# Attention and gate rows: sum and row maximum by one instruction per map, score banks in three pairs

### Which function is being tuned?

```python
# block 1: 8 differential maps (two per head) and 8 of MoBA; bias is masked above the diagonal
scores = q @ k.T * scale + bias           # 256 x 256 a map, causal
probs = softmax(scores)                   # needs the row maximum
x = x + concat(y_d, y_m) @ w_out
x = x + hier_moe(rms_norm(x))
# block 2
x = x + 0.5 * swiglu(rms_norm(x))
scores = where(in_window, q @ k.T * scale, -inf)                  # 16 maps
probs = softmax(concat([scores, sink]))[..., :-1]
logw = where(causal, cum[:, None] - cum[None, :] + i[None, :], -inf)   # 8 gate maps
m_t = maximum(log_inter, max(logw))                               # and exp(logw - m_t)
x = x + merged @ w_out_2
x = x + 0.5 * swiglu(rms_norm(x))
```

### What was edited?

Adding the bias or mask and taking the row maximum become one `tensor_tensor_reduce` for each map: its elementwise result is written as before, and its maximum, begun from a given value, goes to one column. The initial value is -3e38 in block 1, the map's sink in block 2, and 0 for the gates. The separate reductions and the maxima with sink and 0 are gone. Scores go round three pairs of banks (banks 0 to 5) in place of two.

```diff
@@ -22,7 +22,7 @@
 HALVES = D // HALF
 HEAD = 64
 EPS = 1e-6
-MASKED = -1e30
+MASKED, LEAST = -1e30, -3e38
 SCALE = HEAD ** -0.5
 
 
@@ -64,6 +64,7 @@
 GATE_FIRST = 4
 PIECE = KT * HIDDEN
 STEPS = 3
+SCORE_PAIRS = 3
 KH = KT // 2
 
 
@@ -371,6 +372,10 @@
             return PS[:, 4 * (g % 2) + units_of[g].index(n), :]
 
 
+        def score_bank(t, g):
+
+            return 2 * ((8 * t + g) % SCORE_PAIRS)
+
         PT_BANKS = {(0, 0): 3, (0, 1): 6, (1, 0): 4, (1, 1): 8, (2, 0): 2, (2, 1): 4}
         PT_BASE, PT_A, PT_D, n_ps, n_a, n_d = {}, {}, {}, 0, 0, 0
         for key, banks in PT_BANKS.items():
@@ -1049,11 +1054,12 @@
             def scores(base, t, q, k, pairs):
                 n = P * (t + 1)
                 for g in range(pairs):
-                    if t > 0 or g >= 2:
-                        eng.wait_ge(score_used, base + g - 1)
+                    if t > 0 or g >= SCORE_PAIRS:
+                        eng.wait_ge(score_used, base + g + 1 - SCORE_PAIRS)
+                    bank = score_bank(t, g)
                     for m in range(2):
                         a, b = HEAD * m, HEAD * (m + 1)
-                        mm = eng.matmul(PS[:, 2 * (g % 2) + m, 0:n], q(g)[a:b, t * P:(t + 1) * P], k(g)[a:b, 0:n],
+                        mm = eng.matmul(PS[:, bank + m, 0:n], q(g)[a:b, t * P:(t + 1) * P], k(g)[a:b, 0:n],
                                         start=True, stop=True)
                     mm.then_inc(score, 1)
 
@@ -1648,21 +1654,25 @@
 
             eng.wait_ge(bias_loaded, 16)
 
+            def add_and_max(t, a, bank, add, least):
+
+                n = P * (t + 1)
+                return eng.tensor_tensor_reduce(L[t][:, a, 0:n], PS[:, bank, 0:n], add, 1.0, least, ALU.add, ALU.max,
+                                                hs[:, t, 0, a:a + 1])
+
             def masked_logits(t):
                 n = P * (t + 1)
                 for g in range(8):
                     eng.wait_ge(score, 8 * t + g + 1)
-                    b = 2 * (g % 2)
-                    if g < 4:
-                        add = bias[:, g:g + 1, SEQ - n:].broadcast_to([P, 2, n])
-                    else:
-                        add = bias[:, DIFF_HEADS + 2 * (g - 4):DIFF_HEADS + 2 * (g - 4) + 2, SEQ - n:]
-                    eng.tensor_tensor(L[t][:, 2 * g:2 * g + 2, 0:n], PS[:, b:b + 2, 0:n], add, ALU.add).then_inc(score_used, 1)
+                    b = score_bank(t, g)
+                    for m in range(2):
+                        head = g if g < 4 else DIFF_HEADS + 2 * (g - 4) + m
+                        ins = add_and_max(t, 2 * g + m, b + m, bias[:, head, SEQ - n:], LEAST)
+                    ins.then_inc(score_used, 1)
                     if g % 4 == 3:
 
                         mine = slice(2 * g - 6, 2 * g + 2)
                         eng.wait_ge(score_used, 8 * t + g + 1)
-                        link(eng.tensor_reduce(hs[:, t, 0, mine], L[t][:, mine, 0:n], AX_X, ALU.max))
                         eng.tensor_scalar(hs[:, t, 1, mine], hs[:, t, 0, mine], -1.0, None, ALU.mult).then_inc(maxed, 1)
 
             def differential_weights(t):
@@ -1991,17 +2001,17 @@
             eng.wait_ge(conv_silu, 8)
             for t in range(TILES):
                 n = P * (t + 1)
-                mask = prev_causal[:, SEQ - n:].unsqueeze(1).broadcast_to([P, 2, n])
+                mask = prev_causal[:, SEQ - n:]
                 for g in range(8):
                     eng.wait_ge(score, 16 + 8 * t + g + 1)
-                    b = 2 * (g % 2)
-                    eng.tensor_tensor(L[t][:, 2 * g:2 * g + 2, 0:n], PS[:, b:b + 2, 0:n], mask, ALU.add).then_inc(score_used, 1)
+                    b = score_bank(t, g)
+                    for m in range(2):
+                        ins = add_and_max(t, 2 * g + m, b + m, mask, sink[:, 2 * g + m:2 * g + m + 1])
+                    ins.then_inc(score_used, 1)
                     if g % 4 == 3:
 
                         mine = slice(2 * g - 6, 2 * g + 2)
                         eng.wait_ge(score_used, 16 + 8 * t + g + 1)
-                        link(eng.tensor_reduce(hs[:, t, 0, mine], L[t][:, mine, 0:n], AX_X, ALU.max))
-                        link(eng.tensor_tensor(hs[:, t, 0, mine], hs[:, t, 0, mine], sink[:, mine], ALU.max))
                         eng.tensor_scalar(hs[:, t, 1, mine], hs[:, t, 0, mine], -1.0, None, ALU.mult)
                         eng.tensor_tensor(hs[:, t, 3, mine], sink[:, mine], hs[:, t, 0, mine], ALU.subtract).then_inc(maxed, 1)
             for t in range(TILES):
@@ -2033,18 +2043,18 @@
 
             def masked_gates(t):
                 n = P * (t + 1)
-                mask = zero_causal[:, SEQ - n:].unsqueeze(1).broadcast_to([P, 2, n])
+                mask = zero_causal[:, SEQ - n:]
                 for j in range(4):
                     eng.wait_ge(ml_a, 4 * t + j + 1)
-                    eng.tensor_tensor(ML[t][:, 2 * j:2 * j + 2, 0:n], PS[:, 4 + j, :].rearrange("p (m k) -> p m k", m=2)[:, :, 0:n],
-                                      mask, ALU.add).then_inc(ml_used, 1)
+                    for m in range(2):
+                        a = 2 * j + m
+                        ins = eng.tensor_tensor_reduce(ML[t][:, a, 0:n], PS[:, 4 + j, m * SEQ:m * SEQ + n], mask, 1.0, 0.0,
+                                                       ALU.add, ALU.max, hs[:, t, 0, a:a + 1])
+                    ins.then_inc(ml_used, 1)
 
             def gate_maxima(t):
-                n = P * (t + 1)
                 eng.wait_ge(ml_used, 4 * (t + 1))
-                link(eng.tensor_reduce(hs[:, t, 0, 0:8], ML[t][:, :, 0:n], AX_X, ALU.max))
-                link(eng.tensor_scalar(hs[:, t, 0, 0:8], hs[:, t, 0, 0:8], 0.0, None, ALU.max))
-                link(eng.tensor_scalar(hs[:, t, 1, 0:8], hs[:, t, 0, 0:8], -1.0, None, ALU.mult))
+                eng.tensor_scalar(hs[:, t, 1, 0:8], hs[:, t, 0, 0:8], -1.0, None, ALU.mult)
                 eng.tensor_tensor(hs[:, t, 4, 0:8], ga[:, t, 7, 0:8], hs[:, t, 0, 0:8], ALU.add).then_inc(ml_max, 1)
 
             attention_weights(0)
```

### What did one profiled run look like?

One profiled execution on the slowest core, in us unless ns is written; L12 is line 12 of the kernel. 1 busy time (PEld: TensorE's weight loads), 2 busy tenths in 40 slices (PEclk: granted clock), 3 DMA queues, 4 the chain that ended last, 5 costly groups with the idle time before them and its releaser, 6 DMA issues.

```text
span 1129.7 us, 13449 instructions
## 1 busy us (share of the span) xinstructions
PE 1059.8 (94%) x5487; PEld 814.0 (72%) x5487; DVE 567.4 (50%) x716; ACT 422.6 (37%) x540; POOL 49.5 (4%) x57
## 2 busy tenths in 40 slices
PE   7997899999999999999999999958899999999996
PEld 6885787654444467888888998836788887888885
DVE  5577553222222255444445458488755754444443
ACT  4445322222222143334334435373354343334332
POOL 2430000000000000000000000010100000000000
PEclk9996999999999999999999999858999999999999
DMA  8872374999999946555554455401075644555540
GB/s 286 267 271 77 149 312 195 379 417 423 421 421 420 413 126 236 186 186 186 186 186 153 165 187 160 142 35 38 3 260 173 203 143 150 187 188 183 186 149 37
DMA packets 101820, 239.59 MB, mean 212 GB/s; under 512 B 11666, under 2 KB 56810, under 8 KB 86282
## 3 DMA queue, kind: packets, MB, share of 16 engines
q1 hardware_dynamic: 99850, 229.05, 56.2%
q0 software_dynamic: 1920, 9.85, 2.7%
HBM read 237.81 MB, written 3.43 MB: 214 GB/s over the span
## 4 chain that ended last, share of the span: by engine, by line
PE 86%; DVE 8%; ACT 3%; issue 2%; POOL 1%; POOLq 0%; DVEq 0%; ACTq 0%
PE banks L971 19%; PE banks L973 19%; PE banks L972 19%; PE banks L1190 8%; PE banks L1215 5%; PE banks L1168 3%; PE banks L1199 3%; PE banks L978 2%; PE banks L1056 1%; PE banks L1304 1%; ACT weights_hi L642 1%; DVE token_major L1519 1%; PE banks L1103 1%; PE banks L990 1%; PE banks L1183 1%
## 5 line engine op out<-in xcount | busy, mean ns | idle before, releaser
L1539 DVE TENSOR_TENSOR weights_lo<-raw_weights,weights_hi 128x2048 fp32r<-128x2048 f32 x116 | 265.7, 2292 | 229.9 <-ACT weights_hi L642 229.8
L642 ACT ACTIVATE weights_hi<-raw_weights 128x2048 fp32r<-128x2048 f32 x116 | 221.6, 1912 | 194.0 <-PE banks L973 176.0
L971 PE MATMUL banks<-weights_hi,normed_T_hi 128*128 128x512 f32 (+1 forms) x624 | 247.2, 396 | 5.0 <-DVE stage L1869 3.1
L973 PE MATMUL banks<-weights_hi,normed_T_lo 128*128 128x512 f32 (+1 forms) x624 | 242.8, 389 | 0.0
L972 PE MATMUL banks<-weights_lo,normed_T_hi 128*128 128x512 f32 (+1 forms) x624 | 242.2, 388 | 0.0
L971 PEld LDWEIGHTS banks<-weights_hi,normed_T_hi 128*128 128x128 f32 x624 | 118.1, 189 | 36.5 <-issue 10.2
L973 PEld LDWEIGHTS banks<-weights_hi,normed_T_lo 128*128 128x128 f32 x624 | 117.8, 189 | 24.9
L972 PEld LDWEIGHTS banks<-weights_lo,normed_T_hi 128*128 128x128 f32 x624 | 117.9, 189 | 22.5
L971 PE MATMUL banks<-weights_hi,ffn_hidden_T_hi 128*128 128x512 f32 x176 | 68.6, 390 | 3.0 <-DVE ffn_hidden_T_lo L1873 3.0
L973 PE MATMUL banks<-weights_hi,ffn_hidden_T_lo 128*128 128x512 f32 x176 | 68.5, 389 | 0.0
L972 PE MATMUL banks<-weights_lo,ffn_hidden_T_hi 128*128 128x512 f32 x176 | 68.5, 389 | 0.0
(11 more groups left out here) (340 smaller groups left out, 1635.4 us busy)
## 6 DMA issues: line engine op xcount, KB each, us to landing
raw_weights<-in_w_in SPq DMA_DIRECT2D x38, 1024.0 KB, 5.2
raw_weights<-in_ffn_w_gate SPq DMA_DIRECT2D x44, 512.0 KB, 3.9
raw_weights<-in_ffn_w_up SPq DMA_DIRECT2D x44, 512.0 KB, 4.9
raw_weights<-in_ffn_w_down SPq DMA_DIRECT2D x22, 1024.0 KB, 4.7
stage<-in_w_down SPq DMA_DIRECT2D x14, 1024.0 KB, 12.0
expert_weights<-in_w_gate SPq DMA_DIRECT2D x12, 1024.0 KB, 11.4
expert_weights<-in_w_up SPq DMA_DIRECT2D x12, 1024.0 KB, 13.5
expert_weights<-in_w_down SPq DMA_DIRECT2D x12, 1024.0 KB, 13.6
```

The lines of the kernel that those rows point to most:

```text
L642: ins = eng.activation(w_hi[:, slot, :], raw, ACT.Copy)
L971: eng.matmul(dst, x[0], w[0], start=first_one, stop=False)
L973: return eng.matmul(dst, x[1], w[0], start=False, stop=last_one)
L1539: ins = eng.tensor_tensor(w_lo[:, slot, :], raw, w_hi[:, slot, :], ALU.subtract)
```

### What were the times without the change?

| what | value |
| --- | --- |
| time, median of 3 runs (lowest, highest) | 1135.0 us (1133.33, 1135.27) |
| the profiled execution: span | 1129.7 us |
| PE busy, share of the span | 1059.8 us, 94% |
| DVE busy, share of the span | 567.4 us, 50% |
| ACT busy, share of the span | 422.6 us, 37% |
| chain that ended last, share by engine | PE 86%, DVE 8%, ACT 3%, issue 2%, POOL 1% |
| 84 to 117 us (attention, block 1) | PE 23.96, DVE 25.64, ACT 18.01 us busy; PEclk 0.74 |
| 732 to 766 us (attention, block 2) | PE 21.06, DVE 28.87, ACT 21.33 us busy; PEclk 0.60 |
| 766 to 800 us (weights out, gates) | PE 27.23, DVE 26.68, ACT 12.35 us busy; PEclk 0.85 |

### What did the forecast say?

VectorE was taken to bound both attention stages, with TensorE idling for free banks and ScalarE waiting for the last maximum. 4.5 + 7.5 + 2.3 = 14.3 us off 1135.0 gave 1121 us, range 1116 to 1127.

### Faster or slower?

Run time went down by 1.1%.

| | before | with the change |
| --- | --- | --- |
| time, median of 4 runs each (lowest, highest) | 1134.16 us (1131.83, 1135.27) | 1121.33 us (1117.68, 1122.67) |
| the profiled execution: its time, its span | span 1129.7 us | 1122.43 us, 1120.2 us |
| ratio after to before, 95% interval | | 0.9886 (0.9869 to 0.9903) |
| DVE busy | 567.4 us | 552.3 us |

The account below looks back on a forecast made before the run.

Parts of the forecast that it names:

- Cost of the new instruction: Both attention stages: 0.21 us a map of 128 columns, 0.36 us of 256; DVE then needs 9.1 us.
- Pace of tile 1: First stage: with three pairs of banks TensorE sets the pace, 1.05 us a pair, 8.4 us for tile 1.
- What follows in the first stage: After the last score: idle matmuls take 5.42 us, ending after the weights are ready, near 109.4; 4.5 us kept.
- the kept 4.5 us: First attention stage: of a last maximum 7 us earlier, 4.5 us stays as saving.
- The second stage: Second block's attention: path after starts at DVE's last maximum, so 7 us plus up to 1 for sink maxima; counted 7.5.
- a subtraction of 2.31 us: Second stage, at 740.47: the small subtraction ran beside GpSimd work and stays.
- The gates: Between masks and exponentials: the 2.28 us reduction and small maximum go, last mask takes 0.1 us more; 2.3 us saved.
- The way to slower: New instruction passes twice over its data, some 0.6 and 0.85 us a map; 1143 us; slower given 0.04.

### Why the prediction came true, and where its steps did not

The forecast was 1121 us, 14.3 us off, from three terms: 4.5 us in the first attention stage, 7.5 in the second, 2.3 at the gates. The measured median is 1121.33 us, 12.9 us off (11.0 to 14.9). Several of its steps failed on the way and their errors went both ways, so part of the agreement is luck.

**The main cause** is that VectorE no longer reduces each group of eight maps separately while TensorE and ScalarE wait. With the fused instructions and only two pairs of score banks the kernel took 1122.09 us, 10.9 us less than before; with three pairs of banks and the reductions left in, 1129.90 us, 3.5 us less. The fusion carries the result. The third pair is worth 3.5 us where reductions hold VectorE and, on top of the fusion, 2 us by the medians (0.9886 against 0.9904 of the time before), within the noise of the two.

**Cost of the new instruction**: estimated at 0.21 us a map of 128 columns and 0.36 us of 256, back to back. Right for the first block, where successive ones start 0.21 and 0.35 us apart. In the second block, where the initial value is a column of sinks and not a constant, they start 0.27 and 0.41 us apart: 32 x 0.06 = 1.9 us of VectorE that the forecast did not count.

**Pace of tile 1** (the second 128 rows of the first stage): the forecast said that with three pairs of banks TensorE sets the pace, at 1.05 us for the scores of two maps. This step failed. The 1.05 us were measured at a clock of 0.50, in a stretch in which TensorE kept waiting for VectorE. With the change it was back at the full clock near 98.5 us, two maps took 0.70 us, and VectorE set the pace. The last maximum came 10.3 us after the stage's start, not 12.

**What follows in the first stage**: the forecast had the idle matmuls (those of the identity that nothing reads) end last, at 109.4 us, and kept 4.5 of 7 us. The step that failed is which wait ends last. The idle matmuls were done by about 107.2 us; ScalarE, which runs 32 exponentials in 14.1 us, was now without a gap and released the product with the values at 110.69. Relative to the stage's start the product came 6.9 us earlier. Then TensorE's clock gave part of that back. It had sat idle for 2.02 us waiting for ScalarE, the granted clock fell to 0.50 (1.2 GHz), and products and transposes that took 2.89 and 2.79 us took 3.97 and 5.05 us. By the norm after the output projection 3.6 us were left in the trace (a stage by one trace each can be off by 1 to 3 us). With the change in this stage alone the kernel took 1130.33 us, 4.9 us less (2.9 to 6.8), so the kept 4.5 us was a good number for a partly wrong reason. That this idle stretch brings the fall is shown: with nine unread identity matmuls put into it, the clock stayed at 1.00, products and transposes took 2.63 and 2.64 us, the stage was 3.2 us shorter in the trace, and the kernel took 1116.39 us. The length of a stretch alone does not decide it: in the kernel with three pairs and separate reductions TensorE sat idle for 2.42 us in the same stage, and its clock stayed at 1.00.

The Trainium skill, "TensorE: Matmul & The Clock Gate", Part 1, says that a gate halves TensorE's clock according to how busy the engine has lately been. The trace agrees: the scores ran at 0.50 while TensorE was made to wait, and filling the gap took the fall away.

**The second stage**: 7.5 us forecast, since what follows starts from VectorE's last maximum. That step held: with the change too, the chain runs through VectorE's new instructions up to that maximum. With the change there alone the kernel took 1125.87 us, 7.0 us less (5.4 to 8.5). In the trace VectorE's part shrinks from 22.9 to 13.8 us, 9.1 us, and with the change there alone the stage and the gates are 8.9 us shorter (58.0 against 66.9). Why the timed runs show less than that is not explained. The forecast held that a subtraction of 2.31 us beside GpSimd work would stay. It did not quite: before, two small VectorE instructions each waited for the end of a GpSimd one (1.05 and 2.31 us, normally 0.17 and 0.16); after, one did (1.81 us).

The Trainium skill, "SBUF — State Buffer", section "Who interferes with whom", says that a VectorE instruction with two SBUF inputs contends with a GpSimd one that reads SBUF, while one with at most one, outside certain fast modes, does not. The trace agrees for the two instructions that waited before, both of two SBUF inputs, and for the new instructions, with one tensor input in PSUM, which took 0.34 to 0.35 us both beside the GpSimd work and away from it. The one that waited after is a `tensor_scalar` with one SBUF input; whether it ran in one of those modes no run here shows.

**The gates**: 2.3 us forecast. With the change there alone the kernel took 1131.50 us, 2.3 us less, but with 1.0 to 3.4 as its interval, and its trace shows only 1.2 us: 2.1 us up to the transposes ahead of the last products, of which these gave 0.9 back at the lower clock. This term is not contradicted, and not settled.

**The way to slower**, two passes over the data for each new instruction and 1143 us, did not happen: 285 and 419 ns, as a plain addition of that width (420 ns for 256 columns).

### What carries over to other kernels?

Where one engine reduces what it has just written and others wait, let the writing instruction carry the reduction: it cost no more than the addition alone, and the reductions left the chain. A matmul pace read at half clock in a stage full of waits is not the pace after the waits are gone. And when a stage gets faster, look for the new idle stretch in front of the next engine; here 2 us of it brought a clock fall that cost some 3 us of the stage by the traces, and nine unread matmuls bought it back.

### What did the runs show of the hardware?

- An idle stretch of 2.02 us on TensorE, after nearly full work at 2.4 GHz, was followed by about 6 us at 1.2 GHz (also 2.07 us in a second kernel); one of 0.83 us at the same place was not, nor was the filled one. One of 2.42 us, amid the scores of a third kernel, was not either, so that these lengths give no limit.
- `tensor_tensor_reduce` with a constant initial value takes 285 ns for 128 and 419 ns for 256 columns from PSUM, with the accumulator read of some 80 ns hidden beside the next; with a [128, 1] operand as initial value, 345 and 477 ns.
- Small VectorE instructions beside GpSimd work stretched from 0.17 to as much as 2.31 us, until the GpSimd instruction ended.
